# Expert rows combined on chip by slot-to-token products, the overflow loop between experts 16 and 17, and a weight ring of eight places

**Trace summary.** The page is one execution under the profiler, slowest core; times in us unless marked ns, Lnnn a source line. Parts: engine busy times, 40 slices in busy tenths (PEclk is TensorE's granted clock), DMA queues, the critical chain, the costliest instruction groups (busy, mean ns, idle before and its releaser), DMA issues.

```text
span 1786.3 us, 16864 instructions
## 1 busy us (share of the span) xinstructions
PE 1399.9 (78%) x6678; PEld 748.3 (42%) x6678; DVE 601.7 (34%) x1240; ACT 272.2 (15%) x568; POOL 229.0 (13%) x242
## 2 busy tenths in 40 slices
PE   5999976858899879977777777777787877777860
PEld 3888865737786665322222222222222222222220
DVE  1562689699429265111111111111111011110105
ACT  1322310221140131110100101001011010010101
POOL 1000057273025001000000000000000000000004
PEclk8999987978969976999999999999899999999995
DMA  9633320342330743999999999999999999999964
GB/s 398 244 141 142 141 78 17 142 189 95 142 94 0 299 190 150 403 404 413 416 404 416 410 408 415 404 418 409 411 415 402 416 413 405 415 407 416 415 274 180
DMA packets 49483, 533.84 MB, mean 299 GB/s; under 512 B 7424, under 2 KB 7936, under 8 KB 19456
## 3 DMA queue, kind: packets, MB, share of 16 engines
q1 hardware_dynamic: 38912, 506.57, 70.1%
q0 software_dynamic: 4000, 13.24, 2.3%
q10 hardware_dynamic: 6496, 12.98, 1.9%
HBM read 508.23 MB, written 24.54 MB: 298 GB/s over the span
## 4 chain that ended last, share of the span: by engine, by line
DMA 51%; PE 29%; DVE 16%; issue 2%; ACT 1%; POOL 1%; DVEq 0%; SPq 0%; POOLq 0%
DMA ring<-experts_dram 49%; PE ps L414 13%; PE ps L727 8%; DVE cvT L1128 6%; DMA ring<-mix_dram 1%; PE ps L601 1%; DMA ring<-yrows_dram,rowi 1%; PE ps L680 1%; DVE kT L1241 1%; DVE work L1185 1%; PE ps L631 1%; PE ps L646 0%; DVE work L1188 0%; DVE work L328 0%; PE ps L526 0%
## 5 line engine op out<-in xcount | busy, mean ns | idle before, releaser
L727 PE MATMUL ps<-ring,XT 128*64 128x512 f32 x2112 | 516.8, 630 | 172.6 <-DMA ring<-experts_dram 172.4
L727 PEld LDWEIGHTS ps<-ring,XT 128*64 128x64 f32 x2112 | 151.4, 143 | 513.3 <-issue 342.6
L743 PE MATMUL ps<-work,AT 128*64 128x512 f32 x1056 | 240.7, 598 | 47.2 <-DMA work<-experts_dram 47.1
L1442 DVE TENSOR_TENSOR hT<-ps,bcol 128x256 f32<-128x256 f32 x66 | 28.0, 425 | 651.6 <-PE ps L716 651.6
L414 PE MATMUL ps<-hT,ring 128*128 128x264 f32 x1024 | 238.8, 393 | 0.0
L414 PEld LDWEIGHTS ps<-hT,ring 128*128 128x128 f32 x1024 | 197.8, 194 | 34.6 <-issue 0.5
L743 PEld LDWEIGHTS ps<-work,AT 128*64 128x64 f32 x1056 | 70.5, 136 | 194.0 <-issue 119.5
L1128 DVE SCALAR_TENSOR_TENSOR cvT<-uP,pv,cvT 128x256 f32<-128x256 f32 x180 | 135.3, 822 | 0.0
L1554 POOL COPY idxc<-tabi 64x1 int32<-64x1 int32 (+1 forms) x34 | 6.0, 177 | 997.4 <-issue 882.8
L991 ACT ACTIVATE G<-ps 128x512 f32<-128x512 f32 x66 | 39.4, 597 | 511.1 <-PE ps L727 511.1
L1433 DVE COPY gcol<-tabg 128x1 f32<-128x1 f32 (+1 forms) x33 | 5.1, 154 | 232.4 <-ACT yw L1005 232.2
(11 more groups left out here) (348 smaller groups left out, 1347.2 us busy)
## 6 DMA issues: line engine op xcount, KB each, us to landing
ring<-experts_dram SPq DMA_DIRECT2D x132, 2048.0 KB, 28.0
work<-experts_dram SPq DMA_DIRECT2D x66, 2048.0 KB, 28.1
ring<-mix_dram SPq DMA_DIRECT2D x32, 2048.0 KB, 7.8
yrows_dram<-yw ACTq DMA_DIRECT2D x66, 128.0 KB, 8.9
yrows_dram<-S SPq DMA_DIRECT2D x1, 4096.0 KB, 18.8
work<-sdn_dram SPq DMA_DIRECT2D x1, 4096.0 KB, 13.2
s_sample_dram<-work SPq DMA_DIRECT2D x1, 4096.0 KB
hT<-xT_dram SPq DMA_DIRECT2D x1, 1056.0 KB, 9.8
```

Of the source, the lines that this page charges most:

```text
L727: mm = pe.matmul(ps[CAP * h:CAP * (h + 1), j, :], XT[:, k, :], quad(i)[:, k % 4, :], start=(k == 0), stop=(k == KD - 1))
L743: mm = pe.matmul(ps[CAP * h:CAP * (h + 1), 4, :], AT[:, 2 * (i - GU) + a, :], raw(i)[:, a * D + h * 512:a * D + (h + 1) * 512], start=(i = ...
```

**Starting point.**

| what | value |
|---|---|
| time, median of 3 runs (lowest, highest) | 1792.98 us (1791.24, 1796.75) |
| the profiled execution's own time | 1788.43 us |
| its span, first to last instruction | 1786.3 us |
| PE / DVE / ACT / POOL busy share of the span | 78% / 34% / 15% / 13% |
| mean granted TensorE clock | 0.92 of full speed |
| DMA, mean over the span | 299 GB/s |
| chain that ended last: DMA / PE / DVE | 51% / 29% / 16% |

**Task.**

```
h = rmsnorm(x, g_pre_ffn) * (1 + sc2) + sh2
logits = h @ w_router + b_router
top_val, top_idx = top_k(logits, 4);  gates = softmax(top_val)
# tokens of one expert are packed into blocks of 64 slots
gu = xb @ w_gate_up[e] + b_gate_up[e]          # [64, 2048]
act = min(gl, 7) * sigmoid(1.702 * min(gl, 7)) * (clip(up, -7, 7) + 1)
y_pad[block] = act @ w_down[e] + b_down[e]     # [64, 1024]
f[t] = sum over the 4 choices of gates[t, k] * y_pad[slot of (t, k)]
x = x + gt2 * rmsnorm(f, g_post_ffn)
```

**Change tried.** The expert half is written anew; the mixing half stays, apart from the order of buffers in memory and a 4 MB zero fill of `yrows` that is no longer made. `GRP` is now 4, and a part is a 2 MB sixth of an expert's weights. What changes:

- The expert's rows stay on chip (`yw`, two experts, a "pair", side by side in 128 partitions). For each pair DVE builds a matrix [128 slots x 264 tokens] that holds the gate where slot and token meet (`placing`), PE multiplies the pair's rows with it, one 128-channel piece at a time (kind "place", eight products of 264 columns), and DVE adds the product to a feature-major sum `yacc` [128, 8, 264], which starts as the bias product. `yrows`, `fbrows`, `x1rows`, `g2rows` and the gather of the end are gone.
- The tables, the bias and the placing products are "side" jobs on PE, given to fixed places between the expert products by the table `SIDE`; only the table of the first four experts stands ahead of expert 1.
- Tokens are gathered for a pair (128 rows) at once, by POOL without copies of the index.
- The weights go through eight places: the four ring buffers, two new ones (`spare`), two in `work`.
- The overflow loop stands between experts 16 and 17. Before it the first 8 pairs are added up, within it the block's rows are placed and added, and after it the next gather starts.
- The end works feature-major: ACT squares `yacc`, PE sums squares, DVE scales and adds the residual that has stayed in `qT`; SP writes y by channel.

```diff
@@ side jobs
+        for at, kinds in ((-1, (("table", 0),)),
+                          (0, (("table", 1), ("gates", 0))), (1, (("table", 2),)),
+                          (2, [("table", 3)] + [("bias", m) for m in range(4)]),
+                          (3, [("table", 4)] + [("bias", m) for m in range(4, KD)])):
+            SIDE[at] = list(kinds)
...
+        for p in range(PAIRS - 1):
+            for m in range(KD):
+                SIDE[2 * MID - 0.5 if p == MID // 2 - 1 else 4 * p + 4 + m // 2] = SIDE.get(
...
@@ sync
+            def extra(b):
+                e = sp.value_load(obi[0:1, bass.ds(b, 1)], min_val=0, max_val=E - 1)
+                for i in range(PARTS):
+                    sp.wait_ge(part_used, PARTS * MID + i - SLOTS + 1)
+                    sp.wait_ge(o_used, PARTS * b + i + 1)
+                    sp.dma_start(slot[i], A["experts"][bass.ds(e, 1), i, :, :].rearrange("e p n -> p (e n)")
+                                 ).then_inc(o_in[i // 2], 16)
+            for e in range(1, MID):
+                body(e)
+            n = overflow(sp, extra)
+            for i in range(PARTS):
+                sp.wait_ge(o_used, n * PARTS + (i + 1))
+                body(MID, (i,))
...
@@ tensor, one expert
+                side(2 * e)
+                if r == 1 and e + 1 not in (MID, E):
+                    rows_in(p + 1, 0)
+                pe.wait_ge(g_copied, 2 * e + 2)
+                turn(1).then_inc(turned, 1)
+                if e > 0:
+                    pe.wait_ge(y_ready, e)
+                pe.wait_ge(at_ready, 2 * e + 1)
+                down(4, weights(e, 4)).then_inc(part_used, 1)
+                side(2 * e + 1)
...
+            def extra(b):
+                pe.wait_ge(extra_done, b + 1)
+                pe.wait_ge(o_xg, 16 * b + 16)
...
+            side(2 * MID - 0.5)
+            n = overflow(pe, extra)
+            pe.wait_ge(extra_done, n + 1)
+            rows_in(MID // 2, 0)
+            rows_in(MID // 2, 1)
@@ scalar
-                for h in range(2):
-                    act.dma_start(A["yrows"][bass.ds(blk * CAP, CAP), h * 512:(h + 1) * 512], yw[CAP * h:CAP * (h + 1), :]
-                                  ).then_inc(y_out, 16)
+            def rows_back(p, r):
                 for h in range(2):
+                    ins = act.activation(yw[CAP * r:CAP * (r + 1), p, h * 512:(h + 1) * 512], ps[CAP * h:CAP * (h + 1), 4, :], ACT.Copy)
@@ vector
+            def placing(dst, tok, gate):
+                m = dst.shape[0]
+                return dve.tensor_scalar(dst, cxc("iota")[0:m, :], tok, gate, ALU.is_equal, ALU.mult)
...
+            take(2 * MID - 0.5)
+            dve.wait_ge(side_taken, NTH["place", KD * (MID // 2) - 1] + 1)
+            dve.memset(s3[0:1, 2, 0:1], 0.0).then_inc(extra_done, 1)
+            n = overflow(dve, extra)
+            dve.wait_ge(extra_done, n + 1)
@@ gpsimd
+            n = overflow(pool, extra)
+            pool.wait_ge(extra_done, n + 1)
+            pool.tensor_tensor(idxw[:, 1:2], slot_row[0:1, 0:1], slot_row[0:1, 0:1], ALU.add)
+            for p in range(MID // 2, PAIRS):
+                gather(p)
+                pool.wait_ge(xg_in, 16 * (p + 1))
```

More of the change, by code:

```diff
@@ L79 @@
 _at = 0
[L80 to L81 removed]
+for _name, _n in (("iota", NT), ("strict_upper", P), ("tokid", 3), ("valid", 3), ("experts", E), ("blocks", OVF)):
     CX[_name] = (_at, _at + _n)
@@ L401, in _, with body @@
-            sp.wait_ge(out_st, 16 * (6 + len(TILES)))
+            for i in range(2, PARTS):
+                load(0, i)
+            for i in range(2):
+                sp.wait_ge(chunk_done, C_OUT + CPB * (i + 1))
+                load(1, i)
+            sp.wait_ge(rows_out[1], 16)
+            sp.dma_start(bdn, A["bdn"]).then_inc(in_moe, 16)
+            def body(e, parts=range(PARTS)):
+                for i in parts:
+                    if PARTS * e + i >= SLOTS:
+                        sp.wait_ge(part_used, PARTS * e + i - SLOTS + 1)
+                        load(e, i)
@@ new lines, in _ @@
+            for t in range(3):
+                act.wait_ge(rows_out[t], 16)
+            rows_up(0, 0)
+            rows_up(0, 1)
+            for e in range(MID):
+                body(e)
+            n = overflow(act, extra)
+            act.wait_ge(extra_done, n + 1)
+            rows_up(MID // 2, 0)
+            rows_up(MID // 2, 1)
+            for e in range(MID, E):
+                body(e)
+            for m in range(KD):
+                act.wait_ge(side_taken, NTH["place", KD * (PAIRS - 1) + m] + 1)
+                act.activation(fsq[:, m, :], yacc[:, m, :], ACT.Square).then_inc(f_sq, 1)
@@ L1024, in _ @@
+            act.wait_ge(f_ss, 1)
+            act.activation(row[:, 0, :], ps[:, 3, 0:NT], ACT.Sqrt, bias=con("eps")[:, 0:1]).then_inc(f_root, 1)
         @block.vector
@@ new lines, in _ @@
+            dve.wait_ge(extra_done, n + 1)
+            for e in range(MID, E):
+                body(e)
+            take(2 * E)
+            dve.wait_ge(side_taken, len(ORDER))
+            dve.wait_ge(f_root, 1)
+            lk(dve.reciprocal(row[:, 1, :], row[:, 0, :]))
+            lk(dve.tensor_tensor(yacc[:, :, :], yacc[:, :, :], allrow, ALU.mult))
+            lk(dve.tensor_tensor(yacc[:, :, NPR:NT], yacc[:, :, NPR:NT], cg[:, 3, :, 1:], ALU.mult))
+            dve.tensor_tensor(yacc[:, :, NPR:NT], yacc[:, :, NPR:NT], qT[:, :, NPR:NT], ALU.add)
@@ L1476, in _ @@
+            for k in range(KD):
+                dve.scalar_tensor_tensor(out=yacc[:, k, 0:NPR], in0=yacc[:, k, 0:NPR], scalar=cg[:, 3, k, 0:1],
+                                         in1=qT[:, k, 0:NPR], op0=ALU.mult, op1=ALU.add).then_inc(out_ready, 1)
         @block.gpsimd
@@ L1584, in _ @@
-            add_experts(pool, chain, 2)
+            for p in range(MID // 2):
+                gather(p)
[4 more added lines that the diff above has]
+            for p in range(MID // 2, PAIRS):
+                gather(p)
+                pool.wait_ge(xg_in, 16 * (p + 1))
 def consts():
```

815 lines of the change are left out of this document (405 added, 410 removed).

**Estimate beforehand.** The prediction took DMA weight loads to bound the expert half, 31.8 us a block. Its terms, 25.9 + 10.7 + 22.2 - 6 + 32.5 = 85.3 us off 1788.43, gave 1703.1, or 1708 us in the runs' terms, range 1685 to 1738.

**Effect.** Change in run time: -6.3%.

The changed kernel takes 1680.53 us (median of 4 runs, 1676.99 to 1682.51) against 1792.26 us before: a ratio of 0.937, 95% interval 0.9347 to 0.9393. The forecast was 1708 us with a range of 1685 to 1738. The direction was right, but the gain of 112 us is nearly a third more than the 85 forecast. The profiled execution took 1681.34 us with a span of 1679.5, so 106.8 us of span have to be accounted for.

The account below looks back on a forecast made before the run.

Parts of the forecast that it names:

- term 3: Weight stream: without `yrows` writes a load falls from 5.349 to 5.232 us, 22.2 us over 190 loads.
- Term 1: Start of the expert half: first load past the places comes 25.9 us earlier, bounds 20 to 27.4.
- term 4: Overflow loop between experts 16 and 17: DMA stands idle 6 us, bounds 0 and 31.
- gathers get cheaper too: Rival, weight stream: half as many gathers with the same bytes also cost less; 1695 us, chance 0.10.
- Terms 2 and 5: Eight places: two loads fewer, 10.7 us; the end after the last landing: 25.8 instead of 58.3 us, 32.5 us less.
- term 6: Expert half: placing products add 1.8 us an expert on PE, 26.4 against 31.4 of DMA; covered, costed at nothing.
- TensorE as the bound: Rival, expert half: granted clock drops below 0.78, PE outlasts DMA; 2390 us at half clock, chance 0.03.
- writes cost nothing: Rival, weight stream: reads and writes go opposite ways, so dropping `yrows` writes gains nothing; 1730 us, chance 0.12.
- the late start: Rival, start: first gather or an unlanded part holds the first expert another 20 us; 1728 us, chance 0.08.
- the loop drains longer: Rival, overflow loop: PE's empty passes cost 2.2 us each instead of 0.75; 1728 us, 1733 with slow landings, chance 0.12.

Follow-up runs that it names:

- the three programs traced twice: The changed kernel (1680.53 us), the same with six parts kept ahead instead of eight (1691.7 us), and with the gather for experts 17 and 18 issued earlier (1677.11 us).

**Why the prediction was wrong.**

The span fell by 106.8 us. The terms of the forecast against what the two traces show:

| term | forecast us | measured us |
|---|---|---|
| 1 earlier first load | -25.9 | -18.7 (-24.6 without the mixing half's 5.9) |
| 2 two loads fewer | -10.7 | -10.7 (by count) |
| 3 less per load, 190 loads | -22.2 | -57.8 |
| 4 idle DMA in the loop | +6 | +12.7 (8.4 in a second trace) |
| 5 the end | -32.5 | -32.3 |
| sum | -85.3 | -106.8 |

For term 3, 971.3 us from 682.20 to 1653.5, less 12.7 idle, are 5.045 us a load, against the 5.349 that the prediction read.

**Term 3 is the step that failed:** it came to 57.8 us, where its bounds were 0 and 35. Term 1 and term 4 missed the other way by 7.2 and 6.7 us, which by luck hid 14 of the 36. The rival "gathers get cheaper too" failed with term 3. The step said that the shares of the queues add up to 100, so that a queue costs the stream its own share. That holds for the writes (22 forecast, 20 measured by the queues). For the gathers it does not: their share of 2.6 was taken as the whole price, 13 us at half of it, while a gather into half of the partitions makes the weight packets beside it cost 54 us of engine time a MB instead of 38. Moving the rows alone gave 37.6 us in the old kernel, and splitting the gathers cost 33 in the new one. Writes and gathers, 20 and 37.6, together 57.6, match the 57.8 of term 3, although each was measured in a kernel of its own. The trace of before showed it: the earlier trace rows has 411 GB/s at a DMA share of 1.01, and stretches between the gathers ran at 421 to 426. A share alone did not show that the packets took longer; the rate beside it did.

**Term 1** was right to 1.3 us but for the mixing half, which the prediction took as unchanged. After the experts are picked (658.62 now, 652.78 in the earlier trace rows) the gather was forecast to be issued 7.8 us later, and it was 8.5; PE had the rows 5.0 us after that instead of 5.5.

**Term 4** had the chain of the second gap right and its pace a little fast, and it missed the first gap. With T the landing of expert 16's last part (1127.2): block's rows landed T+21.8 (forecast 21.4), gate and up products began T+26.4 (24.1), placed T+61.5 (57.7), next gather landed T+73.3 (69.9), next load T+83.8 (78.8). PE's granted clock was 0.50 in the waits, half of full speed, that is 1.2 of 2.4 GHz, so the 32 products behind each of them took about 10 us (9.84 and 10.08); the 32 products after the first of these took 7.04. Beside that, 14 loads at 4.99 us hide 70 us, not 73. The prediction had no load late before the end of the loop; but the six loads in flight had landed by about T+28, and the block's first part was free at T+32.8, which gives 4.6 of the 12.7 us. PE's empty passes were priced right (the ends of the 16 passes lie between 1187.1 and 1198.3), and they lay beside the gather as forecast: freeing the gather alone gave nothing that can be told, and freeing both took the second gap away.

**Terms 2 and 5** were right, and so was the cover of term 6: PE is busy 220 of 250 us at PEclk 0.99, still below DMA. The case against TensorE as the bound read its waits too short: the view of the earlier trace rows has waits before products of up to 3.2 us, not 1.2, beside the same clock of 0.97. Of the rivals, "writes cost nothing" is refuted by the writes put back, the late start and TensorE as the bound by the rows above, and "the loop drains longer" by the empty passes, which took 0.75 us each and not 2.2: that the gap did grow, by a third of this rival's price, had the reasons given under term 4. The Trainium skill's Runtime: NRT & Kernel Launch, Instruction fetch mechanics, stood for that rival: by it a taken branch waits for a DMA if its target is not among the pages already fetched. Here 15 empty passes took 11.2 us, and from 1187 to 1199 us the DMA queues carried no instruction packets, so no such wait is to be seen. Whether any of the branches left the fetched pages, no run shows.

**What to carry to other kernels.**

When the DMA engines' share is full, read GB/s in short windows beside it. Here a dip at a full share was a small transfer that made the others' packets longer, and its price stood on their account. The small transfer was a gather of 64 rows into one half of the partitions beside a stream of weights; landing its rows in 32 to 95, or fetching 128 at a time, took the dip away. Around a loop that mostly does nothing, ask what each engine's empty passes hold up. Here the next gather and PE's passes ended within 2.2 us of each other (1200.5 and 1198.3), so freeing the gather alone gave nothing that can be told, and freeing both did.

**What was not expected of the hardware.**

- 64 gathered rows of 4 KB in partitions 0 to 63, or in 64 to 127, pull a weight stream of 427 GB/s down to 289 to 321 GB/s for about 4 us each, about 1 us lost each time. In partitions 32 to 95, or as 128 rows, they don't.
- Writing 256 KB an expert from half of the partitions to DRAM beside that stream makes no dip (428 GB/s): it costs its share of the engines' time, 0.11 us a load.
- A clash of DVE and POOL in the mixing half goes either way (5.22 us of DVE and 5.39 of POOL, or 12.72 and 2.35), the same way in both executions of the three programs traced twice. The end of the mixing half lies up to 7 us apart between programs with the same convolution.
